# The MLP stage of a two-block transformer kernel: weight splits behind the activation combinations, and token transposes through two PSUM banks

## What was changed

Three things. On VectorE and ScalarE the split of the weights of products 0 and 1 moves from ahead of the combinations of a unit to behind them; on VectorE it also starts a unit later (from unit 5), and the last of the four comes after the last low part. In the product loop both halves of the next weights are split ahead of an addition, where the addition stood between them. In quarter 0 the token transposes use two PSUM banks in place of four and come one for each unit, and the copy of a turned tile stands ahead of the relu of its unit.

```diff
-        TURN_BANKS = [ob[0], ob[1], sc[0], sc[1]]
...
             def token_out(k):
                 e.wait_ge(*PE.at(f"x_turned{k}"))
-                e.activation(xT[:, k, :], TURN_BANKS[k % NT][:, :], ACT.Copy).then_inc(*AC.done(f"x_tokens{k}"))
+                e.activation(xT[:, k, :], ob[k % 2][:, :], ACT.Copy).then_inc(*AC.done(f"x_tokens{k}"))
...
             for q in range(QUARTERS):
                 for j in range(IN_UNITS):
+                    if q == 0:
+                        token_out(j)
                     relu(q, j)
+                    combos_high(q, j)
                     if j >= 4:
                         weights_high(q, (j - 4) // 2, (j - 4) % 2)
-                    if q == 0 and 1 <= j <= KT // 2:
-                        token_out(2 * j - 2)
-                        token_out(2 * j - 1)
-                    combos_high(q, j)
...
             def tokens_turned(k):
                 e.wait_ge(*AC.at(f"nfsq{k}"))
-                if k >= NT:
-                    e.wait_ge(*AC.at(f"x_tokens{k - NT}"))
+                if k >= 2:
+                    e.wait_ge(*AC.at(f"x_tokens{k - 2}"))
                 for t in range(NT):
-                    last = e.transpose(TURN_BANKS[k % NT][:, t * P:(t + 1) * P], xT[:, k, t * P:(t + 1) * P], ident)
+                    last = e.transpose(ob[k % 2][:, t * P:(t + 1) * P], xT[:, k, t * P:(t + 1) * P], ident)
...
-                return {"U": AC.at(f"x_tokens{KT - 3}"), "V": AC.at(f"x_tokens{KT - 1}"), "W": V.at("nfroot")}[chain]
+                return {"U": AC.at(f"x_tokens{KT - 1}"), "V": V.at("nfroot"), "W": V.at("nfroot")}[chain]
...
-                        if j <= KT // 2:
-                            tokens_turned(2 * j - 2)
-                            tokens_turned(2 * j - 1)
+                        tokens_turned(j - 1)
+                        if j == IN_UNITS - 1:
+                            tokens_turned(j)
...
             for q in range(QUARTERS):
                 for j in range(IN_UNITS):
                     squared(q, j)
-                    if j >= 4:
-                        weights_low(q, (j - 4) // 2, (j - 4) % 2)
                     if j:
                         combos_low(q, j - 1)
                     combos(q, j)
...
+                    if j >= 5:
+                        weights_low(q, (j - 5) // 2, (j - 5) % 2)
                 combos_low(q, IN_UNITS - 1)
+                weights_low(q, 1, 1)
                 for i in range(PRODUCTS):
                     if i + 2 < PRODUCTS:
-                        weights_low(q, i + 2, 0)
+                        for h in range(2):
+                            weights_low(q, i + 2, h)
                     add_product(q, i)
-                    if i + 2 < PRODUCTS:
-                        weights_low(q, i + 2, 1)
```

## The program it belongs to

```python
D_FF = 4 * D_MODEL
...
        hm = rms_norm(x, norm_mlp[l]) @ mlp_w1[l]
        x = x + jnp.square(jax.nn.relu(hm)) @ mlp_w2[l]
    return x
```

## Baseline

| | |
|---|---|
| time, median (range) | 1812.84 us (1811.81 to 1817.33) |
| profiled execution, its own time / its span | 1817.33 us / 1815.5 us |
| mean granted TensorE clock | 0.980 |
| TensorE busy | 1748.9 us (96%) |
| VectorE busy | 1114.7 us (61%) |
| ScalarE busy | 538.6 us (30%) |
| GpSimd busy | 1084.2 us (60%) |
| chain that ended last | PE 82%, DVE 12%, ACT 2% |

### Profiler output for the unedited kernel

One profiled execution on the slowest core, in us unless ns is written; L12 is line 12 of the kernel. 1 busy time (PEld: TensorE's weight loads), 2 busy tenths in 40 slices (PEclk: granted clock), 3 DMA queues, 4 the chain that ended last, 5 costly groups with the idle time before them and its releaser, 6 DMA issues.

```text
span 1815.5 us, 25531 instructions
## 1 busy us (share of the span) xinstructions
PE 1748.9 (96%) x9082; PEld 1459.2 (80%) x9082; DVE 1114.7 (61%) x1690; ACT 538.6 (30%) x1018; POOL 1084.2 (60%) x812
## 2 busy tenths in 40 slices
PE   6999999999999999999999999989999979898997
PEld 4888888888888888888888778877878868777776
DVE  4754736564455545555443888896374776767767
ACT  4121121201232222322221247455334332222222
POOL 3656556699655444555457669873074847565663
PEclk9999999999999999999999999999999999999898
DMA  9523222394332222332223322100131434141301
GB/s 352 175 78 95 82 71 78 93 341 147 115 100 85 76 78 76 92 91 75 75 87 93 104 64 64 54 24 25 59 93 46 127 107 143 43 138 48 128 12 47
DMA packets 258925, 176.13 MB, mean 97 GB/s; under 512 B 5856, under 2 KB 241184, under 8 KB 257568
## 3 DMA queue, kind: packets, MB, share of 16 engines
q1 hardware_dynamic: 251776, 151.01, 27.8%
q10 hardware_dynamic: 7072, 24.07, 3.6%
HBM read 172.31 MB, written 2.62 MB: 96 GB/s over the span
## 4 chain that ended last, share of the span: by engine, by line
PE 82%; DVE 12%; ACT 2%; SPq 1%; issue 1%; DMA 1%; ACTq 0%; DVEq 0%
PE acc L425 12%; PE acc L427 12%; PE acc L426 12%; PE sc L1814 2%; PE acc L473 2%; PE acc L474 2%; PE acc L475 2%; DVE mlp_low L3399 2%; PE acc L2480 2%; PE acc L2482 1%; PE acc L2481 1%; DVE mlp_group L3392 1%; DVE mlp_group L3393 1%; SPq L737 1%; PE acc L455 1%
## 5 line engine op out<-in xcount | busy, mean ns | idle before, releaser
L860 POOL TENSOR_SCALAR wh<-raw 128x1024 fp32r<-128x1024 f32 (+1 forms) x168 | 194.0, 1155 | 490.6 <-PE acc L427 137.6
L863 POOL TENSOR_TENSOR wl<-raw,wh 128x512 fp32r<-128x512 f32 x328 | 456.3, 1412 | 14.0
L425 PE MATMUL acc<-hh,wh 128*128 128x512 f32 x672 | 275.0, 409 | 0.2 <-ACT att_q L1134 0.2
L427 PE MATMUL acc<-hh,wl 128*128 128x512 f32 x672 | 263.2, 392 | 0.0
L426 PE MATMUL acc<-hl,wh 128*128 128x512 f32 x672 | 262.6, 391 | 0.0
L966 POOL TENSOR_TENSOR mlp_blocks<-mlp_blocks 128x512 f32<-128x512 f32 x64 | 111.0, 1755 | 100.5 <-DVE wl L3405 99.2
L425 PEld LDWEIGHTS acc<-hh,wh 128*128 128x128 f32 x672 | 126.9, 189 | 29.0 <-POOL wl L863 1.7
L427 PEld LDWEIGHTS acc<-hh,wl 128*128 128x128 f32 x672 | 126.6, 188 | 27.9
L426 PEld LDWEIGHTS acc<-hl,wh 128*128 128x128 f32 x672 | 127.0, 189 | 27.2 <-issue 2.4
L2480 PE MATMUL acc<-hh,wh 128*128 128x512 f32 x256 | 99.9, 390 | 0.4 <-ACT mlp_kept L1571 0.4
L2482 PE MATMUL acc<-hh,wl 128*128 128x512 f32 x256 | 99.6, 389 | 0.0
(11 more groups left out here) (619 smaller groups left out, 4300.3 us busy)
## 6 DMA issues: line engine op xcount, KB each, us to landing
raw<-in_att_w_in SPq DMA_DIRECT2D x64, 512.0 KB, 3.9
raw<-in_ret_w_in SPq DMA_DIRECT2D x48, 512.0 KB, 3.9
raw<-in_mlp_w SPq DMA_DIRECT2D x32, 512.0 KB, 3.9
mlp_blocks<-in_mlp_w SPq DMA_DIRECT2D x16, 1024.0 KB, 5.0
ada_w<-in_ada_w ACTq DMA_DIRECT2D x8, 1536.0 KB, 7.2
raw<-in_w_in SPq DMA_DIRECT2D x23, 512.0 KB, 3.6
ada_w<-in_ada_w SPq DMA_DIRECT2D x16, 512.0 KB, 9.2
raw<-in_ret_w_out SPq DMA_DIRECT2D x16, 512.0 KB, 3.6
```

The costliest lines, as they stand in the source:

```text
L425: e.matmul(bank[:, :], wh[:, s, k, :], rhs_high(k), start=(start and k == 0), stop=False)
L427: last = e.matmul(bank[:, :], wl[:, s, k, :], rhs_high(k), start=False, stop=(stop and k == k1 - 1))
L860: e.tensor_scalar(wh[:, s, 0:k1, :], raw[:, s, 0:k1, :], 1.0, 1.0, ALU.mult, ALU.mult).then_inc(high_done, 1)
L863: low = e.tensor_tensor(wl[:, s, k0:k0 + KT // 2, :], raw[:, s, k0:k0 + KT // 2, :], wh[:, s, k0:k0 + KT // 2, :].bitcast(F32), ALU.subtract)
```

## On the chip

Run time went up by 0.58%.

The kernel with the change takes 1824.05 us (median of 4 runs, 1823.58 to 1824.88), the kernel before 1812.67 us in the same comparison: 11.4 us more, a ratio of 1.0058 with a 95% interval of 1.0040 to 1.0076. The forecast was 1811 us, no change, in a range of 1802 to 1830.

The account below looks back on a forecast made before the run. It took TensorE as the limit in the MLP's first matrix, VectorE at each quarter's seam. Quarter 0 at 5.8 us more and 7.5 us less in quarters 1 to 3 gave -1.7 us: 1811 us, range 1802 to 1830.

Parts of the forecast that it names:

- quarter 0 at 5.8 us: MLP quarter 0: relus wait behind token copies, unit 4's about 7 us later, quicker rounds give little back; 5.8 us more.
- the waits that the prediction named: TensorE: in quarter 0 a later unit waits for a relu held by a token copy; product 2 waits for its addition.
- what the quicker rounds of units 5 to 7 give back: Quarter 0: quicker rounds give back little of some 7 us beyond what product 2's later weights take.
- 2.5 us less in each other quarter: Quarters 1 to 3: last relu earlier, product 2 later behind it; net 2.5 us less each, 7.5 us in all.
- The first half of the step: Units from 4 on: two of three combination steps lose about 1 us each; last relu some 6 us earlier.
- The second half: Last relu to product 2: later weight splits, GpSimd sums and the addition make about 17 us where it was 13.2.
- the addition behind both splits: Product loop on VectorE: the addition product 2 waits for queues behind both splits; within the about 17 us, no own size.
- The rival for the slower side: Each quarter ends 3.5 us later instead of earlier; with quarter 0, 1831 us; no own chance, slower overall 0.38.
- Its second form: Units' combinations on VectorE stay at 1.5 us; each quarter then ends 3.5 us later, 1831 us in all.
- Its first form: GpSimd's sums merely move beside other VectorE work; each quarter then ends 3.5 us later, 1831 us in all.

## Afterwards

### Why the prediction was wrong

It forecast no change, from quarter 0 at 5.8 us more and quarters 1 to 3 at 2.5 us less each. A quarter of the MLP is eight units of TensorE (the first matrix), each followed by a relu, and then seven products with the second matrix; its length is counted here from its first square to that of the next, in quarter 0 from the sum of squares for the norm. The kernel became 11.4 us slower, because quarter 0 took 11.7 us more and the other quarters gave next to nothing back. The range held the time, and the waits that the prediction named are in the trace; both terms of the sum were mis-sized, and both came out on the slower side.

**The main cause: quarter 0's relus wait behind token copies.** In quarter 0 the change puts the copy of a turned token tile ahead of the relu of its unit on ScalarE, while TensorE turns that tile only after the next unit, and the matmuls two units on need this relu's bank. Quarter 0 grew from 101.40 to 113.14 us; the other quarters kept their length (93.64 and 93.65, 94.35 and 94.55, 92.1 and 90.7 us). With this token part alone put into the kernel before, it took 1823.45 us and quarter 0 112.39 us; with everything but this part, 1813.54 us against 1813.83, and 100.51 us. With the relu merely moved ahead of the copy the whole change took 1815.96 us, and quarter 0 103.22 us.

**The step that failed first: quarter 0 at 5.8 us; it measured 11.7.** It has three pieces.

The first is what the quicker rounds of units 5 to 7 give back. The forecast had the relu of unit 4 about 7 us late and product 2 about 4 us later behind the last relu, so its 5.8 us leave about 5 us for these rounds and the last relu 2 us late. The relu of unit 4 was 8.8 us late, the rounds gave back 3.9, and the last relu came 4.9 us later from the sum of squares (58.24 against 53.34 us). The rounds gave less than the 6.9 us of quarter 1 because the loop of copy and turn still set their pace: the relus of units 4, 5 and 6 started 7.4 us apart (1465.87, 1473.30, 1480.71), where they were 5.4 and 6.1 us apart in quarter 1.

The second: from the last relu to product 2 it took 18.39 us in place of 13.27, 5.1 us more than before.

The last 1.7 us are TensorE's clock behind product 2's start, for which the sum had no term. Product 2's first 15 matmuls started some 0.43 us apart, after a wait of 4.96 us. The last relu and product 2 of quarter 0, before and then after:

```profile
1487.32 0.58 ACT L1571 ACTIVATE mlp_group<-acc 128x512 f32<-128x512 f32 x1
...
1500.59 0.79 PE L2508 MATMUL ob<-wh,mlp_high 128*128 128x512 f32 x1
...
1487.32 0.59 ACT L1570 ACTIVATE mlp_group<-acc 128x512 f32<-128x512 f32 x1
...
1505.71 0.79 PE L2506 MATMUL ob<-wh,mlp_high 128*128 128x512 f32 x1 [4.96 <-DVE xT L3419]
1506.31 0.63 PE L2507 MATMUL ob<-wh,mlp_low 128*128 128x512 f32 x1
1506.73 0.63 PE L2508 MATMUL ob<-wl,mlp_high 128*128 128x512 f32 x1
```

At the full clock starts lie 0.23 us apart. In the kernel before six of product 2's matmuls there ran at the lower clock.

**The second step that failed: 2.5 us less in each other quarter; it measured nothing in quarters 1 and 2, and 1.4 us in quarter 3.** The forecast's own figures, a last relu 6 us earlier and 17 us in place of 13.2 behind it, make 2.2 us. The first half of the step held well. Moving the weight splits behind the combinations was said to bring the last relu some 6 us earlier; from the relu of unit 4 to that of unit 7 the time fell from 25.39 to 18.54 us. The reason held too: a 128x256 subtraction of two SBUF operands took 1.52 us beside GpSimd's sum and takes 0.42 us without it. This agrees with the Trainium skill, SBUF — State Buffer, Who interferes with whom, by which a VectorE instruction with two inputs in SBUF contends with a GpSimd instruction that reads SBUF.

The second half was short. From the last relu to product 2 it is 18.82 us, not 17, and in the rows of the chain it is the low part of 128x1280 and the two splits that follow it which grew, as they now lie beside GpSimd's sums instead:

```profile
1587.91 3.78 POOL L965 TENSOR_TENSOR mlp_blocks<-mlp_blocks 128x512 f32<-128x512 f32 x2 [4.42 <-DVE wl L3403]
...
1588.03 2.53 DVE L3397 TENSOR_TENSOR mlp_low<-mlp_group,mlp_high 128x1280 fp32r<-128x1280 f32 x1 [0.20 <-ACT mlp_high L1577]
1590.49 3.55 DVE L3403 TENSOR_TENSOR wl<-mlp_blocks,wh 128x1024 fp32r<-128x1024 f32 x2
```

In these rows of quarter 1 after, GpSimd's sum and VectorE start together; the low part takes 2.53 us where those of units 4 to 6 take 1.48 or 1.49 us, and two splits 3.55 us where one alone has 1.22. So product 2 started 1.2 us earlier (37.36 us after the relu of unit 4, against 38.58), and the lower clock took it back: the first eight matmuls of product 2 started 0.32 to 0.60 us apart, where before only the first gap was wide (0.44 us), and from product 2's start to the next quarter's first square it was 35.16 us, against 33.93.

**What was seen but not priced: the addition behind both splits.** The prediction named it as one link of the chain to product 2. It is the link that ate the gain of the late splits. With the addition alone put back between the two halves, the kernel took 1809.97 us, 14.1 us less than the change as made, its quarters 1 and 2 took 89.92 and 89.93 us, and product 2 of quarter 1 followed product 1 with no wait. In quarters 1 and 2 the late splits are worth 3.7 and 4.4 us over the kernel before, and queueing the addition takes them away.

**The rival for the slower side came true in part.** The prediction gave two forms of it, at 3.5 us more in each quarter and 1831 us in all; with 5.8 us and three quarters at 3.5 us the sum is 1829 us. Its second form, combinations that stay at 1.5 us, did not occur (0.42 us). Its first form, GpSimd's sums merely moved beside other VectorE work, did: beside the low part and the splits above, and beside the squares of units 6 and 7. The square of unit 6 in quarter 1 after took 1.53 us, where it was 0.69 us before:

```profile
1575.54 1.53 DVE L3381 TENSOR_TENSOR mlp_group<-mlp_group 128x512 f32<-128x512 f32 x1 [1.64 <-ACT mlp_group L1570]
```

Its price did not come: quarters 1 and 2 kept their length and did not grow by 3.5 us.

### What to carry to other kernels

An instruction put ahead of another in one engine's queue makes that other wait for everything the first waits for: before moving one, follow its wait back to the engine that releases it and see whether that engine needs the second. Here a copy of 0.60 us ahead of a relu closed a loop between ScalarE and TensorE and cost 8 to 10 us in one quarter (8.1 us by the medians, 9.9 us by the quarter's length), and an addition queued behind a split that hangs on another engine's sum cost some 14 us over four. When a split or copy releases another engine, ask what will run beside that engine's work: here the order that freed the subtractions put the contention on the squares, the last low part and the splits.

### What the runs showed of the hardware

The lower clock did not depend on how long TensorE stood in one wait alone. In quarter 1 after, the matmuls behind a wait of 2.86 us still started 0.23 us apart, and those behind a second wait of 1.90 us did so at first and then fell to 0.43 us while TensorE was busy, after four matmuls. In the kernel with the addition put back, the same product had a wait of 2.87 us, and there the starts were 0.43 us apart from the third matmul behind it. The rows are of product 1 in quarter 1 after:

```profile
1587.93 0.47 PE L2506 MATMUL sc<-wh,mlp_high 128*128 128x512 f32 x1 [2.86 <-DVE wl L3403]
1588.24 0.39 PE L2507 MATMUL sc<-wh,mlp_low 128*128 128x512 f32 x1
...
1592.83 0.50 PE L2506 MATMUL sc<-wh,mlp_high 128*128 128x512 f32 x1 [1.90 <-DVE wl L3403]
1593.17 0.40 PE L2507 MATMUL sc<-wh,mlp_low 128*128 128x512 f32 x1
...
1593.92 0.63 PE L2507 MATMUL sc<-wh,mlp_low 128*128 128x512 f32 x1
1594.35 0.63 PE L2508 MATMUL sc<-wl,mlp_high 128*128 128x512 f32 x1
```

Nor did a wait of one length always end alike. In quarter 0 the matmuls of the third unit follow a column sum, a token turn and a wait of 1.27 us. With the change as made they kept starts 0.23 us apart (granted clock 1.00 from 1444.37 to 1451.00); with the addition put back, where this stretch has the same code, eight of them started some 0.43 us apart (granted clock 0.80 from 1446.77 to 1455.10):

```profile
1446.77 0.47 PE L2478 MATMUL acc<-hh,wh 128*128 128x512 f32 x1 [1.27 <-ACT mlp_kept L1570]
...
1447.71 0.63 PE L2478 MATMUL acc<-hh,wh 128*128 128x512 f32 x1
```

So where short waits replace long ones, the matmuls behind them may still pay the lower clock. Product 2 of quarter 0 had 15 slow matmuls behind its wait of 4.96 us after the change, and six, with no wait of its own, before it.
